# A shifted copy between SBUF tiles split in two pieces of 112 and 15 partitions, behind a small load in its queue, and its consumer two chunks later

**Trace summary.** The page is one execution under the profiler, slowest core; times in us unless marked ns, Lnnn a source line. Parts: engine busy times, 40 slices in busy tenths (PEclk is TensorE's granted clock), DMA queues, the critical chain, the costliest instruction groups (busy, mean ns, idle before and its releaser), DMA issues.

```text
span 1166.1 us, 16555 instructions; the slowest of 8 cores (1152.8 to 1166.1 us)
## 1 busy us (share of the span) xinstructions
PE 1018.0 (87%) x6755; PEld 872.7 (75%) x6755; DVE 616.9 (53%) x1167; ACT 359.7 (31%) x657; POOL 189.1 (16%) x287
## 2 busy tenths in 40 slices
PE   2799999999998096878769998699999699999897
PEld 2378998789995094666548877398889478999897
DVE  3744222364611065867695562699979942136521
ACT  3343232425422066777432242300000234010001
POOL 1000000000000053830060000028883000000000
PEclk9899999999998587999969999699999788999999
DMA  9644232222320200000280019143037400789930
GB/s 299 225 155 171 73 109 69 95 98 94 107 57 17 54 7 1 1 1 1 73 256 1 1 56 310 72 153 137 1 132 270 154 1 1 261 286 340 343 130 19
DMA packets 24818, 134.97 MB, mean 116 GB/s; under 512 B 4040, under 2 KB 5911, under 8 KB 19495
## 3 DMA queue, kind: packets, MB, share of 16 engines
q1 hardware_dynamic: 24231, 133.37, 33.1%
q10 hardware_dynamic: 288, 0.54, 0.1%
q0 software_dynamic: 224, 0.01, 0.1%
HBM read 131.80 MB, written 0.52 MB: 113 GB/s over the span
## 4 chain that ended last, share of the span: by engine, by line
PE 29%; DVE 14%; DMA 5%; issue 2%; ACT 1%; SPq 0%; DVEq 0%; ACTq 0%
PE ps L1566 8%; PE ps L1753 7%; DVE relu_dots L2251 4%; PE ps L1989 3%; DMA weight_ring<-in_up 3%; PE ps L1892 3%; DMA own_rope_tables<-in_own_rope 2%; DVE conv_T L2322 2%; PE ps L1963 2%; DVE conv_sums L2322 2%; PE ps L1766 1%; PE ps L1924 1%; PE ps L1940 1%; PE ps L1783 1%; DVE y_high L112 1%
## 5 line engine op out<-in xcount | busy, mean ns | idle before, releaser
L553 DVE TENSOR_TENSOR w_in_low<-w_in_ring,w_in_high 128x1024 fp32r<-128x1024 f32 (+2 forms) x52 | 61.0, 1186 | 156.3 <-ACT w_in_high L439 155.9
L360 PE MATMUL ps<-w_in_high,h_split 128*128 128x256 f32 x576 | 125.5, 286 | 0.0
L360 PEld LDWEIGHTS ps<-w_in_high,h_split 128*128 128x128 f32 x576 | 98.0, 194 | 0.1
L365 PE MATMUL ps<-h_split,w_in_high 128*128 128x512 f32 (+2 forms) x336 | 96.2, 394 | 1.6 <-DVE h_split L546 1.6
L1753 PE MATMUL ps<-own_h_T,weight_ring 128*128 128x130 f32 (+1 forms) x704 | 90.1, 292 | 4.2 <-DVE own_h_T L2170 4.2
L1753 PEld LDWEIGHTS ps<-own_h_T,weight_ring 128*128 128x128 f32 x704 | 89.1, 197 | 6.1 <-DVE own_h_T L2170 4.5
L1753 PE MATMUL ps<-h_T,weight_ring 128*128 128x130 f32 x640 | 74.1, 278 | 5.0 <-DMA weight_ring<-in_up 5.0
L1753 PEld LDWEIGHTS ps<-h_T,weight_ring 128*128 128x128 f32 x640 | 73.6, 194 | 5.5 <-issue 5.5
L439 ACT CAST w_in_high<-w_in_ring 128x1024 fp32r<-128x1024 f32 (+2 forms) x52 | 52.8, 1019 | 79.0 <-DMA w_in_ring<-in_w_in 79.0
L365 PEld LDWEIGHTS ps<-h_split,w_in_high 128*128 128x128 f32 (+2 forms) x336 | 61.0, 182 | 18.2 <-issue 2.0
L360 PE MATMUL ps<-w_in_low,h_split 128*128 128x256 f32 x192 | 55.1, 287 | 0.0
(11 more groups left out here) (428 smaller groups left out, 2101.1 us busy)
## 6 DMA issues: line engine op xcount, KB each, us to landing
weight_ring<-in_win SPq DMA_DIRECT2D x12, 2048.0 KB, 8.6
w_in_ring<-in_w_in SPq DMA_DIRECT2D x44, 512.0 KB, 4.1
weight_ring<-in_up SPq DMA_DIRECT2D x11, 2048.0 KB, 12.6
down_side<-in_down SPq DMA_DIRECT2D x10, 704.0 KB, 13.7
w_mod_shift_scale<-in_w_mod SPq DMA_DIRECT2D x3, 2048.0 KB, 22.3
weight_ring<-in_down SPq DMA_DIRECT2D x3, 1408.0 KB, 9.4
w_mod_gate<-in_w_mod SPq DMA_DIRECT2D x4, 1024.0 KB, 7.0
w_out<-in_w_out SPq DMA_DIRECT2D x2, 2048.0 KB, 11.2
```

What stands on the lines that cost most here:

```text
L360: mm = nc.tensor.matmul(ps[:, b + i // 2, WIDE * (i % 2):WIDE * (i % 2 + 1)], h[:, k, P * i:P * (i + 1)], w, start=start, stop=stop)
L365: mm = nc.tensor.matmul(ps[0:width, b + g, :], w[:, first:first + width], h[:, k, :], start=start, stop=stop)
L553: nc.vector.tensor_tensor(w_tile(w_parts_in[1], v, k0, k1), w_tile(w_ring, v, k0, k1), w_tile(w_parts_in[0], v, k0, k1).bitcast(F32), ALU. ...
```

**Old kernel.**

| what | before |
|---|---|
| median of 3 runs | 1177.31 us (1174.08 to 1179.48) |
| profiled execution, its own time | 1167.9 us |
| span of its slowest core | 1166.1 us |
| spans of the 8 cores | 1152.8 to 1166.1 us |
| mean granted TensorE clock, core by core | 0.933 to 0.944 |
| TensorE busy (matmul) | 1018.0 us, 87% |
| VectorE busy | 616.9 us, 53% |
| ScalarE busy | 359.7 us, 31% |
| GpSimd busy | 189.1 us, 16% |

**Reference program.**

```python
def mlstm_branch(u, v, i_pre, f_pre, ..., hn_g, skip):
    cu = silu(causal_conv(u, conv_w, conv_b))
    q = einsum('bshd,hde->bhse', ch, wq) * (M_DH ** -0.5)
    k = einsum('bshd,hde->bhse', ch, wk)
    def step(carry, inp):                      # for each chunk
        s = einsum('bhtd,bhsd->bhts', qb, kb) * exp(dmat - m_t[..., None])
        num = w_inter[..., None] * einsum('bhed,bhtd->bhte', C, qb) + einsum('bhts,bhse->bhte', s, vb)
        ...
        C_next = carry_scale[..., None, None] * C + einsum('bhs,bhse,bhsd->bhed', ws, vb, kb)
    ...
    return (h + skip * cu).astype(u.dtype)

def stickbreak_branch(q, k, v):
    z = einsum('bhqd,bhsd->bhqs', qb, kh) * (S_DH ** -0.5)
    log_keep = where(strict, log_sigmoid(-z), 0.0)
    suffix = cumsum(log_keep, axis=-1, reverse=True) - log_keep
    a = where(strict, exp(log_sigmoid(z) + suffix), 0.0)
    return einsum('bhqs,bhsd->bhqd', a, vh)
```

**Modification.** The load of the skip rows goes from third to first place in the SyncE queue of the block. The copy of the values moved by one token, from partitions 0 to 126 to partitions 1 to 127, is issued as two DMAs, of 112 and of 15 partitions, instead of one of 127. GpSimd's subtractions for `dv`, two tiles at a time, are made in chunks 2 to 5 instead of 0 to 3, and so their wait for the copies (now 48 instead of 32, for three DMAs instead of two) comes two chunks later. What is computed stays the same.

```diff
--- before.py
+++ after.py
@@ -734,9 +734,10 @@
         with nc.Block() as block:
             @block.sync
             def _(sp):
-                sp.dma_start(dv[1:P, :, :], avsv[0:P - 1, :, P:P + SW]).then_inc(dv_in, 16)
+                sp.dma_start(skip_rows[:, :], a["m_skip"].to_broadcast([P, MW])).then_inc(skip_in, 16)
+                for t0, t1 in ((0, 112), (112, P - 1)):
+                    sp.dma_start(dv[t0 + 1:t1 + 1, :, :], avsv[t0:t1, :, P:P + SW]).then_inc(dv_in, 16)
                 sp.dma_start(dv[0:1, 1:TT, :], avsv[P - 1:P, 0:TT - 1, P:P + SW]).then_inc(dv_in, 16)
-                sp.dma_start(skip_rows[:, :], a["m_skip"].to_broadcast([P, MW])).then_inc(skip_in, 16)
                 sp.dma_start(alibi[:, :, :], a["alibi"]).then_inc(alibi_in, 16)
                 for e in range(2):
                     sp.dma_start(sink[:, 3 * e:3 * e + 3], a["a_sinks"].rearrange("o (j e) -> o e j", e=2)[:, e, :]
@@ -889,11 +890,11 @@
                         pool.wait_ge(kw_ready, c + 1)
                     rows_of = keys[:, c].rearrange("p h e -> p (h e)")
                     nc.gpsimd.tensor_tensor(rows_of, rows_of, skip_rows[:, :], ALU.mult).then_inc(skipped, 1)
-                    if c < TT // 2:
-                        if c == 0:
-                            pool.wait_ge(dv_in, 32)
+                    if 2 <= c < 2 + TT // 2:
+                        if c == 2:
+                            pool.wait_ge(dv_in, 48)
                             pool.wait_ge(dv_ready, 1)
-                        two = slice(2 * c, 2 * c + 2)
+                        two = slice(2 * c - 4, 2 * c - 2)
                         nc.gpsimd.tensor_tensor(dv[:, two, :], dv[:, two, :], avsv[:, two, P:P + SW], ALU.subtract).then_inc(dv_ready, 1)
 
             @block.vector
```

**Estimate beforehand.** The prediction took the mLSTM stage's wait as a stop of the whole core: 30.4 us of wait plus 3.5 to 4.4 us of half clock, together 34 us off 1177.3, forecast 1143.5 us, range 1136 to 1153.

**Outcome.** New time over old: 0.9717, so faster.

| what | before | after |
|---|---|---|
| median | 1177.61 us (4 runs, 1174.08 to 1179.48) | 1144.65 us (4 runs, 1142.17 to 1146.23) |
| ratio to before, 95% interval | | 0.9717 (0.9684 to 0.9749) |
| profiled execution, its own time | 1167.9 us | 1142.17 us |
| span of its slowest core | 1166.1 us | 1140.4 us |
| TensorE busy | 1018.0 us, 87% | 1039.2 us, 91% |

The last row is the time from the first weight load of the mLSTM block to that of the next block, read in the trace of each core and averaged. The kernel became 33.0 us faster. On a second chip, beside the kernel before on the same chip (1170.6 us), it took 1133.2 us, 37.4 us less, ratio 0.9689 (0.9653 to 0.9725).

What follows compares the result with a forecast made beforehand.

Steps and rivals of the forecast that it cites:

- the wait of 30.4 us: mLSTM stage: the first state matmul's wait for GpSimd stops the whole core; removing it gains 30.4 us.
- That 112 partitions spread and 127 do not: Moved copy of the values: 112 = 16 x 7 partitions should spread over all engines, 56 pieces each, some 3 us.
- The clock behind the stop: TensorE after the mLSTM stop: granted clock 0.50, 1.2 GHz; without the stop 3.5 to 4.4 us go too.
- The sum: Whole kernel: 30.4 us of wait and 3.5 to 4.4 us of clock, together 34 us of 1177.3.
- The later differences: GpSimd from the third chunk, near 381: they add 1.3 us to 1.8 us of work in a 4.2 us chunk.
- The time for one piece: Copy of 127 partitions: 41.2 us over 1,016 pieces of 1 KB one after another, 41 ns each.
- the strongest counter-case: Pieces stay on one engine, third chunk stops, lower clock behind takes 10 us: 1178 us; same 0.03, slower 0.01.

**Why the prediction was right.**

**Main cause.** Before, the DMA copy of 127 partitions ran on one DMA engine of sixteen (a share of 0.07, 23 GB/s), and the SyncE queue behind it was held for 41.2 us. The skip rows were issued behind it, GpSimd waited for them, and TensorE's first state product waited 30.4 us for GpSimd with every other engine dry. The cut of the copy into 112 and 15 partitions alone, with the queue order and the subtractions where they were before, brought the mLSTM block (from its first TensorE weight load to that of the next block, mean of eight cores) from 86.7 to 52.1 us; with the whole change it lasts 51.5 us.

**Where the stop was, and that it counted in full.** The prediction held that the wait of 30.4 us was a stop of the whole core with everything behind it. In the changed kernel, on core 1, the state product starts 0.3 us after the transposes ahead of it. From the block's first weight load to the first state product the eight cores took 50.3 us in the mean before and 19.1 us after. That is 31.2 us less, 0.8 us more than the wait of the one core that the sum used.

**That 112 partitions spread and 127 do not.** The prediction read this from the share of 0.07 and the factors of 112. Two more cuts show it, each with a large piece one partition away from a known one: with 126 and 1 (126 is one less than 127) the queue was held 3.6 us and the block lasted 52.2 us, with 113 and 14 (113 is one more than 112) it was held 37.2 us and the block lasted 81.6 us. 113 is smaller than 126 but prime, like 127, so the size of the piece is not what decides. The Trainium skill, page "DMA: Bandwidth & Descriptors", section "Why a DMA increments its semaphore by 16 and not by 1", says that a transfer issued from SyncE uses the largest number of engines up to 16 that divides the outermost dimension of both sides, and names one engine for 127 partitions. By that rule, the traces agree: 0.07 of sixteen for 127 and for 113, 0.89 for 126, 1.04 in the stretch of the piece of 112.

**The clock behind the stop.** The prediction added 3.5 to 4.4 us for TensorE at a granted clock of 0.50, 1.2 GHz, behind the stop. From the first to the last state product core 1 took 28.9 us before and 24.5 us after, 4.4 us less, the clock at 1.00 throughout. The cores differ in it: 26.5 to 29.2 us before, mean 28.1, and 24.5 us on each core after. The mean is thus 3.6 us, at the lower end of what was added. The Trainium skill, page "TensorE: Matmul & The Clock Gate", section "Part 1: The HAM clock gate", has an idle TensorE fall to 1.2 GHz and a busy one return to 2.4. By that rule, the trace agrees: the same eight matmuls took 1.58 us behind the idle stretch and 0.84 us without it.

**The sum.** 34 us were predicted, as 30.4 and 3.5 to 4.4. The block gave 31.2 us up to the first state product, 3.6 us between the state products and 0.4 us behind them, 35.2 us together. The medians moved by 33.0 us on the first chip and 37.4 us on a second. So the mechanism and the size of the terms came out, but that the predicted 1143.5 us stands only 1.2 us below the measured 1144.65 is partly luck: the block gave 1.2 us more than the sum, and the median moved 2.2 us less than the block.

**The later differences.** The prediction had GpSimd's subtractions of the values (the consumer of the copy) wanted near 381, with the copies landed and room in GpSimd's chunk. They started at 380.3 with no wait, and GpSimd still idled 1.0 us per chunk. But they were not needed for the gain: with the copy cut, and the queue order and the subtractions left as before, the block was only 0.5 us longer. They matter if the copy stays slow, and then two chunks are too few. With the copy whole, the skip rows first and the subtractions two chunks later, TensorE stopped for 19.6 us at the fourth chunk and the block gained only 9.9 us; with the copy whole, the skip rows first and the subtractions behind the last chunk the kernel took 1139.2 us, against 1133.2 us for the changed kernel on the same chip.

**What was off.** The time for one piece. The prediction took the row of 41.2 us for the copy of 127 partitions, divided it by its 1,016 pieces of 1 KB and had 41 ns. That row (line 738 of the kernel before) is the issue of the small copy of 7 KB behind the large one. The issue of the large one itself is the row ahead of it:

```profile
356.21 0.85 SPq L737 DMA_DIRECT2D stick_value_steps<-av_sv  x1
```

The transfer goes on after the long issue has ended. At 23 GB/s a piece of 1 KB takes 44.5 ns, and the whole copy 45 us. Where the copy was left whole behind the skip rows, the long issue ended at 399.3 and GpSimd, which waited for the copy, was released 6.8 us later, at 406.1. In between the DMA engines were still at work at about the rate of one engine, here in that kernel, core 1 (stretch, its length, busy PE, PEld, DVE, ACT, POOL, then PEclk, DMA share, GB/s):

```profile
400.00:401.00 1.00, 0.00 (x0) 0.00 (x0) 0.00 (x0) 0.00 (x0) 0.00 (x0) 0.50 0.09 28
```

This did not touch the sum, since the change takes the slow copy away, but it made TensorE's stop in that kernel 19.6 us, where about 15 had been expected.

**What the strongest counter-case assumed.** That the pieces would still go through one engine: they did not. That a lower clock in the stages behind would take back 10 us: this came in part. In the profiled execution the cores 0 to 3 took 9.7 us longer from the first matmul of the first layer's last projection to the end (561.2 to 570.9 us in the mean of four), the cores 4 to 7 1.4 us. The last 1,256 matmuls of that part on core 3, before and then after (the same columns):

```profile
1004.70:1150.50 145.80, 142.57 (x1256) 142.06 (x1255) 55.23 (x169) 12.36 (x24) 0.00 (x0) 0.99 0.68 240
```
```profile
980.60:1134.00 153.40, 152.68 (x1256) 152.49 (x1255) 55.20 (x169) 12.38 (x24) 0.00 (x0) 0.91 0.66 229
```

The work is the same, and it took 7.6 us longer at a granted clock of 0.91 in place of 0.99. On the second chip the changed kernel took 561.3 us from the first layer's last projection to the end, as a mean of eight cores, and the kernel before 561.0 us on the first, so the changed program does not have to pay it. In all four executions behind the changed kernel's median on the first chip the cores 0 to 3 had the lower clock (0.926 to 0.930 in their mean, the others 0.937 to 0.948); why is open. It is the main part of why the profiled executions differ by 25.7 us where the block gave 35.2, and TensorE's busy time rose with it, from 1018.0 to 1039.2 us for the same number of matmuls; on the second chip it was 1017.6 us.

**What to carry to other kernels.**

A DMA share near one sixteenth while a large copy runs (0.07 here) is the sign of a transfer on one engine: look at its partition count, and cut it so that the large piece has a divisor near 16 (112 + 15, or 126 + 1), before rearranging who waits for it. A load on which a whole block waits stands ahead of anything large in its queue; a slow copy that can't be cut may be hidden behind its consumer, but then the consumer has to move past the whole length of the copy, not part of it. Price a stop of all engines at its full wait plus a few microseconds of half clock behind it.

**What the runs showed of the hardware.**

The issue of a DMA behind a large one on a single engine is itself held (41.2 us for a copy of 7 KB), and everything else in that queue with it, while the issue of the large one took 0.85 us: the row with the long time is not the row of the slow transfer.

How long TensorE stays at half clock behind a stop differs from core to core in the same execution: between the first and last state product eight cores took 26.5 to 29.2 us for work that takes 24.5 us at full clock. With the copy cut into 113 and 14, core 1 was back at 1.00 in a stretch that began 4.3 us after TensorE's restart at 402.7. The same core of the kernel before still had 0.50 until 416, 9 us after its restart at 406.8, though TensorE was busy throughout. The two stretches, that of the kernel before first (stretch, its length, busy PE, PEld, DVE, ACT, POOL, then PEclk, DMA share, GB/s):

```profile
407.00:416.00 9.00, 9.00 (x48) 8.71 (x49) 4.33 (x11) 3.39 (x13) 8.79 (x9) 0.50 0.08 24
```
```profile
407.00:417.00 10.00, 10.00 (x102) 9.76 (x101) 8.01 (x25) 8.31 (x32) 8.81 (x9) 1.00 0.01 2
```
